# Indirect transfers from GpSimd for the token rows of the experts' places

## The chip, the cores and the metric

One core of one Trainium2 chip runs the kernel. The metric is the device time of one execution in microseconds (us). Three executions of the kernel before took 1635.54, 1635.93 and 1630.93 us, median 1635.54 us.

## What is computed

Two layers of a trunk work on 384 tokens of 1024 features (128 of a prompt, 256 of a sample). Layer 0 has an RG-LRU and a gated DeltaNet mixer, layer 1 a gated linear attention mixer. Each layer ends with a mixture of 16 experts of which every token uses two. All is float32. The part that the change touches is the mixture:

```python
def _moe(h, router_w, router_b, w_gate, w_up, w_down):
    s = jax.nn.sigmoid(jnp.einsum('btd,de->bte', h.astype(F32), router_w.astype(F32)))
    ...
    _, top_idx = lax.top_k(jnp.where(in_group, sel, -jnp.inf), TOP_K)
    ...
    hid = jax.nn.silu(jnp.einsum('btd,edf->btef', h, w_gate)) * jnp.einsum('btd,edf->btef', h, w_up)
    hid = hid * gates[..., None].astype(h.dtype)
    return jnp.einsum('btef,efd->btd', hid, w_down)
```

## The kernel before

The five engines run programs of their own and meet at semaphores. SyncE (SP) issues nearly all loads. Weights come in units of 1 MB (128 partitions of 8 KB) into a ring of 6 slots; during the experts another 6 slots in `work` join them, so that two experts (6 units each) are held at a time.

**Mixer of layer 0.** Its heads are worked in two groups, g = 0 and 1. In each, SP loads 32 units (`group_unit`, L539); units 12 to 31 hold the modulation weights that TensorE (PE) multiplies in `modulate_units` (L617) between the steps of the scan. After unit 21 SP stores the two states (L550). In group 0 alone it then issues 22 copies of 256 KB (BLANKS, L554) from a block of zeros in HBM into the tensor `x_slots`, which clears it; units 22 to 31 are queued behind them on SP.

**Places of the experts.** The router's result is turned on VectorE (DVE) into an order of the experts: experts 0 and 1 come first, the others by their number of tokens. The work goes over 16 places p. Places 0, 1, 3, 6, 9 and 12 are wide, 128 rows of 1024 features; the other ten are narrow, 64 rows. A narrow place's rows are cut in halves of 512 features, laid on partitions 0 to 63 and 64 to 127. `x_slots` and `y_slots` in HBM have 1408 rows, 128 or 64 for each place. If an expert has more tokens than its place, a dense path runs instead (it did not run here).

**Order of the work.** In `experts` (DVE, from L2346) a few constants are made (L2348 to L2351), and `route` (from L2265) starts when the router's sigmoid on ScalarE (ACT, L1588) is there. It counts the tokens, and writes `flag` (does all fit) and `slot_ids` (each token's two rows). `order_experts` writes `expert_at`, by which SP picks the weights of p = 2 and on. Then DVE makes the selection matrices by which PE gathers places 0 and 1 with matmuls (`gather`, L1038), and GpSimd (POOL) scatters all tokens' rows to `x_slots` with six indirect transfers (`place_tokens`, L1800). For p from 2 on ACT loads the place's rows from `x_slots` (`load_x`, L1619 and L1621), two transfers for each place, PE transposes them (`turn_x`, L1091), and projects them (`project_wide` L1050, `project_narrow` L1068); after the down projection (`down_wide` L1101, `down_narrow` L1113) ACT copies the result to `y_tok` and stores it in `y_slots` (`store_y`, L1646 and L1648), again two transfers for each place. All rows of a place are moved, used or not. At the end POOL fetches each token's two results with six indirect transfers (`fetch_results`, L1812), and PE weighs and adds them (L1161, L1162).

Here is how many tokens the places have, worked out from the reference's inputs and its router. Layer 0, p = 0 to 15: 82, 52, 47, 97, 43, 36, 94, 35, 35, 85, 27, 26, 56, 23, 16, 14. Layer 1: 42, 65, 50, 73, 49, 47, 68, 45, 44, 61, 42, 39, 54, 37, 32, 20. Each sums to 768 of the 1408 rows.

Of the kernel before, what the change touches and what calls it, by code (L numbers as in the profile page):

```python
# [12 lines left out]
P = 128  # L13
D = 1024
KD = D // P
# [9 lines left out]
DK = 128  # L25
E, DE = 16, 512
GLA_H, GLA_V = 4, 256
# [125 lines left out]
def build(nc, ws, vec, const, x_in, rw_in, tail_in, tail2_in, w2_in, lruw_in, s_gdn, s_gla, y_out, st_lru, st_gdn,  # L153
# [7 lines left out]
    with ctx:  # L161
# [17 lines left out]
        flag = ctx.enter_context(nc.sbuf_tensor("flag", [P, 10 + E], mybir.dt.int32))  # L179
        slot_ids = flag[:, 4:10]  # L180
        expert_at = flag[:, 10:10 + E]
        x_slots = nc.dram_tensor("x_slots", [ROWS, D], F32)[:, :]
        y_slots = nc.dram_tensor("y_slots", [ROWS, D], F32)[:, :]
        work = sb("work", [P, WORK])
# [125 lines left out]
        upper, places = tk(P), tk(CAP)  # L310
        logits = tk(T)
# [196 lines left out]
        def _(sp):  # L508
# [53 lines left out]
            def stream_experts(layer):  # L562
# [7 lines left out]
                sp.wait_ge(routed, 4 * layer + 4)  # L570
# [29 lines left out]
            sp.wait_ge(stored, 16 * (BLANKS + 1) + 16 * (KD // 2))  # L600
# [4 lines left out]
        def _(pe):  # L605
# [384 lines left out]
            def experts(layer):  # L990
# [19 lines left out]
                pe.wait_ge(routed, 4 * layer + 1)  # L1010
# [9 lines left out]
                pe.wait_ge(routed, 4 * layer + 2)  # L1020
# [6 lines left out]
            def picked(layer):  # L1027
# [58 lines left out]
                def turn_x(p):  # L1086

                    pe.wait_ge(x_tok_loaded[p % 2], (p // 2) * 32 + 224 * layer)
# [83 lines left out]
            def dense(layer):  # L1172

                phase = f"moe{layer}"
                with pe.Fori(0, E // 2) as ep:
# [56 lines left out]
                pe.sem_inc(x_turned, 32)  # L1232
# [121 lines left out]
        def _(act):  # L1354
# [229 lines left out]
            def experts(layer):  # L1584
# [9 lines left out]
                act.wait_ge(routed, 4 * layer + 2)  # L1594
# [6 lines left out]
            def picked(layer):  # L1601
# [12 lines left out]
                def load_x(p):  # L1614
                    n = p % 2
                    for half in range(2):
                        src = x_rows[RANK_AT[p]][:, half * 512:(half + 1) * 512]
                        if p in WIDE_AT:
                            act.dma_start(x_tok[n][:, half * 512:(half + 1) * 512], src).then_inc(x_tok_loaded[n], 16)  # L1619
                        else:  # L1620
                            act.dma_start(x_tok[n][half * NARROW:(half + 1) * NARROW, 0:512], src)\  # L1621
                                .then_inc(x_tok_loaded[n], 16)

# [7 lines left out]
                def store_y(p):  # L1631
                    n = p % 2
                    act.wait_ge(y_tok_stored[n], p // 2 * 32 + (32 + 288 * layer))
# [8 lines left out]
                    act.wait_ge(p_y_read, 2 * p + 3 + 33 * layer)  # L1642
                    for half in range(2):
                        dst = y_rows[RANK_AT[p]][:, half * 512:(half + 1) * 512]
                        if p in WIDE_AT:
                            act.dma_start(dst, y_tok[n][:, half * 512:(half + 1) * 512]).then_inc(y_tok_stored[n], 16)  # L1646
                        else:
# [3 lines left out]
                x_rows = [x_slots[ROW_AT[r]:ROW_AT[r + 1]] for r in range(E)]  # L1651
                y_rows = [y_slots[ROW_AT[r]:ROW_AT[r + 1]] for r in range(E)]
                act.sem_inc(p_y_read, 1)
                for n in range(2):
                    act.sem_inc(y_tok_stored[n], 32)
                take_x(0, bank[0:2])
                take_x(1, bank[5:7])
                act.wait_ge(x_scattered, 96 + 96 * layer)
                for p in range(2, 4):
                    load_x(p)  # L1660
                silu(0)
                for p in range(E):
# [8 lines left out]
                    if p + 4 < E:  # L1671
                        load_x(p + 4)
# [4 lines left out]
            def dense(layer):  # L1677
                for n in range(2):
                    act.sem_inc(y_tok_stored[n], 288)
                    act.sem_inc(x_tok_loaded[n], 224)  # L1680
# [75 lines left out]
        def _(pool):  # L1756
# [36 lines left out]
            def place_tokens(layer):  # L1793

                pool.wait_ge(stored, 16 * (BLANKS + 1))
                pool.wait_ge(htok_read, layer + 1)
                pool.wait_ge(routed, 4 * layer + 3)
# [6 lines left out]

            def fetch_results(layer):

                pool.wait_ge(x_scattered, 96 + 96 * layer)
                for b in range(2):
                    pool.wait_ge(y_tok_stored[b], 288 * (layer + 1))
# [8 lines left out]
            place_tokens(0)  # L1818
            fetch_results(0)
# [14 lines left out]

            place_tokens(1)
            fetch_results(1)


        @block.vector
        def _(dve):  # L1840
# [424 lines left out]
            def route(layer):  # L2265
# [35 lines left out]
                dve.wait_ge(routed, 4 * layer + 1)  # L2301
# [17 lines left out]
                dve.wait_ge(routed, 4 * layer + 2)  # L2319
# [11 lines left out]
                dve.wait_ge(routed, 4 * layer + 3)  # L2331

            def order_experts(layer):
# [10 lines left out]
                dve.wait_ge(routed, 4 * layer + 4)  # L2344

            def experts(layer):  # L2346
# [4 lines left out]
                line(V.tensor_tensor_scan(places, ones, ones, 0.0, ALU.mult, ALU.add))  # L2351
                route(layer)
# [7 lines left out]
            def picked(layer):  # L2360

                for e in range(2):
                    for t in range(NT):
                        last = TS(sel[e][:, t, :], places, rank[:, t, e:e + 1], None, ALU.is_equal)
                    last.then_inc(sel_done, 1)
                for k, hot in enumerate((rt_o1, rt_o2)):
# [31 lines left out]
            def dense(layer):  # L2398
                for t in range(NT):
                    dve.wait_ge(y_back[t], 32 * (layer + 1))  # L2400
# [250 lines left out]
```

## Time and profile before

| what | us or share |
|---|---|
| three executions, median | 1635.54 |
| the profiled execution, its own time | 1626.42 |
| its span, first to last instruction | 1624.6 |
| PE busy | 1453.6 (89%) |
| DVE busy, ACT busy, POOL busy | 480.9, 481.1, 149.8 |
| mean share of the 16 DMA engines, q1 (SP's loads) | 49.8% |
| the same, q10 (ACT's transfers) | 4.4% |
| the same, q0 (POOL's indirect transfers) | 2.1% |

The chain of work that ended last is 69% PE and 10% DMA. The experts of layer 0 take the stretch from about 663 to 985 us of the span, those of layer 1 from about 1273 to 1597 us.

### The profile page before, as it was taken

How to read it: one execution, taken by the hardware profiler on the slowest of the kernel's cores; microseconds unless marked ns; L12 is line 12 of the kernel's file. 1: busy time of each engine (PE TensorE's matmuls, PEld its weight loads, DVE VectorE, ACT ScalarE, POOL GpSimd, SP SyncE). 2: the span in 40 equal slices, each digit the busy share in tenths (PEclk: the TensorE clock that was granted, in tenths of full speed). 3: DMA queues.
4: the chain of work that ended last, by engine and by line, in shares of the span. 5: the costliest groups of instructions: out<-in, count | busy, mean ns of one | idle time of the engine just before them, and what ended most of it. 6: DMA issues, size and time to landing. Idle time of an engine off the chain costs nothing.

```text
span 1624.6 us, 18141 instructions
## 1 busy us (share of the span) xinstructions
PE 1453.6 (89%) x7056; PEld 851.5 (52%) x7056; DVE 480.9 (30%) x1200; ACT 481.1 (30%) x866; POOL 149.8 (9%) x206
## 2 busy tenths in 40 slices
PE   5999998899999799599999986999999599999984
PEld 2556566556567555354333325577775354333334
DVE  3566733365763200500000003644322500000002
ACT  2575521375533200311111113532331311111112
POOL 0000043000025000100000001033330100000001
PEclk9998988998998899699999997889999799999998
DMA  9321239721136710858999975104023759999973
GB/s 367 133 84 45 86 127 341 305 97 52 57 114 266 303 53 26 339 178 360 399 402 409 403 298 207 56 14 168 10 95 103 285 185 360 399 397 405 403 301 123
DMA packets 65465, 355.61 MB, mean 219 GB/s; under 512 B 7968, under 2 KB 8224, under 8 KB 28256
## 3 DMA queue, kind: packets, MB, share of 16 engines
q1 hardware_dynamic: 48032, 317.68, 49.8%
q10 hardware_dynamic: 13888, 24.13, 4.4%
q0 software_dynamic: 3456, 12.58, 2.1%
q8 instruction: 60, 0.98, 0.2%
q14 instruction: 29, 0.24, 0.0%
HBM read 332.86 MB, written 27.27 MB: 222 GB/s over the span
## 4 chain that ended last, share of the span: by engine, by line
PE 69%; DMA 10%; ACT 8%; DVE 6%; issue 3%; SPq 2%; ACTq 0%; POOL 0%; DVEq 0%; POOLq 0%
PE bank L821 12%; PE bank L1050 10%; DMA ring<-ws 6%; PE bank L1068 5%; PE bank L1101 5%; PE bank L984 5%; PE bank L1265 4%; DMA work<-ws 3%; PE bank L1113 3%; PE bank L617 3%; PE bank L1341 2%; PE bank L1276 2%; PE bank L1038 2%; PE bank L1286 1%; SPq L554 1%
## 5 line engine op out<-in xcount | busy, mean ns | idle before, releaser
L821 PE MATMUL bank<-hT,ring 128*128 128x384 f32 x768 | 261.9, 497 | 0.0
L821 PEld LDWEIGHTS bank<-hT,ring 128*128 128x128 f32 x768 | 146.6, 195 | 96.5 <-issue 6.1
L1050 PE MATMUL bank<-ring,work 128*128 128x512 f32 x192 | 93.9, 644 | 11.3 <-DMA ring<-ws 11.2
L2381 DVE TENSOR_TENSOR work<-bank,work 128x512 f32<-128x512 f32 x12 | 8.3, 693 | 310.6 <-PE bank L1050 310.6
L1050 PE MATMUL bank<-work 128*128 128x512 f32 x192 | 88.8, 615 | 5.5 <-DMA work<-ws 5.5
L984 PE MATMUL bank<-mix,ring 128*128 128x384 f32 x256 | 85.1, 497 | 6.8 <-DVE mix L2250 6.8
L1265 PE MATMUL bank<-hT,ring 128*128 128x384 f32 x256 | 86.3, 498 | 2.4 <-ACT work L1701 1.4
L617 PE MATMUL bank<-ring,small 128*32 128x256 f32 x768 | 55.2, 437 | 29.0 <-DMA ring<-ws 21.8
L2383 DVE TENSOR_TENSOR work<-bank,work 64x512 f32<-64x512 f32 x20 | 13.7, 684 | 218.4 <-ACT work L1629 189.4
L1068 PE MATMUL bank<-work 128*64 128x512 f32 x320 | 74.1, 596 | 3.6 <-DMA work<-ws 3.6
L1050 PEld LDWEIGHTS bank<-ring,work 128*128 128x128 f32 x192 | 38.3, 205 | 65.1 <-issue 50.6
L1629 ACT ACTIVATE work<-bank 64x512 f32<-64x512 f32 x20 | 11.9, 596 | 203.8 <-PE bank L1068 203.8
L984 PEld LDWEIGHTS bank<-mix,ring 128*128 128x128 f32 x256 | 49.7, 195 | 41.8 <-DVE mix L2250 6.9
L1068 PE MATMUL bank<-ring,work 128*64 128x512 f32 x320 | 70.9, 595 | 0.0
L1265 PEld LDWEIGHTS bank<-hT,ring 128*128 128x128 f32 x256 | 49.6, 195 | 37.8 <-ACT work L1701 2.5
L1050 PEld LDWEIGHTS bank<-work 128*128 128x128 f32 x192 | 37.0, 196 | 56.0 <-issue 48.8
L1812 POOL DMA_INDIRECT mix<-y_slots,flag x12 | 12.0, 999 | 580.3 <-DMA y_slots<-work 577.2
L1983 DVE SCALAR_TENSOR_TENSOR work<-work,small 128x387 f32<-128x387 f32 x64 | 39.8, 622 | 78.0 <-ACT work L1482 75.9
L617 PEld LDWEIGHTS bank<-ring,small 128*32 128x32 f32 x768 | 25.2, 123 | 53.1 <-issue 29.9
L1068 PEld LDWEIGHTS bank<-work 128*64 128x64 f32 x320 | 22.8, 137 | 53.6 <-issue 45.5
L1377 ACT ACTIVATE hT<-xT 128x384 f32<-128x384 f32 x24 | 11.8, 518 | 122.4 <-DVE xT L2259 86.0
L1068 PEld LDWEIGHTS bank<-ring,work 128*64 128x64 f32 x320 | 22.3, 137 | 47.4 <-issue 47.2
(392 smaller groups left out, 2289.3 us busy)
## 6 DMA issues: line engine op xcount, KB each, us to landing
ring<-ws SPq DMA_DIRECT2D x192, 1024.0 KB, 9.6
work<-ws SPq DMA_DIRECT2D x96, 1024.0 KB, 13.8
y_slots<-work ACTq DMA_DIRECT2D x24, 256.0 KB, 5.9
x_slots<-s_gla SPq DMA_DIRECT2D x22, 256.0 KB, 5.2
work<-x_slots ACTq DMA_DIRECT2D x40, 128.0 KB, 6.8
y_slots<-work ACTq DMA_DIRECT2D x40, 128.0 KB, 7.7
work<-x_slots ACTq DMA_DIRECT2D x16, 256.0 KB, 8.2
xT<-x_in SPq DMA_DIRECT2D x2, 1536.0 KB, 9.8
```

What stands on the lines that cost most here:

```text
L617: last = mm(out[j:j + 32], cs[:, k, :], w[:, :, k, :], start=(k < 4), stop=(k >= 4))
L821: last = mm(bank[b % 2][:, 0:T], w[:, b % 2, k, :], hT[:, k, :], start=(k == 0), stop=(k == KD - 1))
L984: last = mm(bank[m % 2][:, 0:T], w[:, k, :], mix[:, k, :], start=(k == 0), stop=(k == 2 * KD - 1))
L1038: last = mm(bk[half][:, m * CAP:(m + 1) * CAP], htok[:, t, f * P:(f + 1) * P], sel[e][:, t, :], start=(t == 0), stop=(t == NT - 1))
L1050: last = mm(bank[2 + kind][:], xg[p % 2][:, k, :], w[:, k % 4, :], start=(k == 0), stop=(k == KD - 1))
L1068: last = mm(out, x[:, k % 4, k // 4, :], w[:, k % 4, :], start=(k == 0), stop=(k == KD - 1))
L1101: last = mm(bank[5 + half][:], hidT1[:, j * P:(j + 1) * P], w[:, j % 2, half * 512:(half + 1) * 512], start=(j == 0), stop=(j == 3))
L1113: last = mm(bank[5][half * NARROW:(half + 1) * NARROW], hidT1[:, j * NARROW:(j + 1) * NARROW], w[:, j % 2, half * 512:(half + 1) * 512], s ...
L1265: last = mm(bank[2 * i + m][:, 0:T], w[:, m, k, :], hT[:, k, :], start=(k == 0), stop=(k == KD - 1))
L1276: last = mm(bank[4 + t // 2][:, t % 2 * 256:t % 2 * 256 + 256], hT[:, k, t * P:(t + 1) * P], w[:, k, :], start=(k == 0), stop=(k == KD - 1))
L1341: last = mm(bank[m % 2][:, 0:T], w[:, m % 2, k, :], mix[:, k, :], start=(k == 0), stop=(k == KD - 1))
L1983: link(STT(a, x[:, n:n + 387], w[:, n:n + 1], a, ALU.mult, ALU.add), g * CONV)
```

## The change

Loads and stores of token rows leave ACT for POOL. A new DVE routine `token_rows` writes for each place and partition the row that it has in `x_slots`, or, beyond the place's count of tokens, a number that is out of bounds; the indirect transfers take these numbers and leave out what is out of bounds. Each place has one load and one store, with rows of 4 KB in a wide place and of 2 KB in a narrow one, where it was two of each with rows of 2 KB. POOL waits for its scatters and for the row numbers, loads p = 2 and 3, and then for each p waits for `x_turned` before it loads p + 4, and for `p_y_read` before it stores p. Since rows are now left out, `x_tok` is set to zero once per layer, and `y_slots` is cleared like `x_slots`, with 22 copies of 256 KB in group 1.

```diff
-                if g == 0:
-                    zeros, blank = s_gla[GLA_H], x_slots.rearrange("(p r) d -> p (r d)", p=DK)
-                    for r in range(BLANKS):
-                        sp.dma_start(blank[:, r * 512:(r + 1) * 512], zeros.rearrange("p a b -> p (a b)"))\
-                            .then_inc(stored, 16)
+                zeros, blank = s_gla[GLA_H], (x_slots, y_slots)[g].rearrange("(p r) d -> p (r d)", p=DK)
+                for r in range(BLANKS):
+                    sp.dma_start(blank[:, r * 512:(r + 1) * 512], zeros.rearrange("p a b -> p (a b)"))\
+                        .then_inc(stored, 16)
...
-                    act.wait_ge(p_y_read, 2 * p + 3 + 33 * layer)
-                    for half in range(2):
-                        dst = y_rows[RANK_AT[p]][:, half * 512:(half + 1) * 512]
-                        if p in WIDE_AT:
-                            act.dma_start(dst, y_tok[n][:, half * 512:(half + 1) * 512]).then_inc(y_tok_stored[n], 16)
-                        else:
-                            act.dma_start(dst, y_tok[n][half * NARROW:(half + 1) * NARROW, 0:512])\
-                                .then_inc(y_tok_stored[n], 16)
...
-                    if p + 4 < E:
-                        load_x(p + 4)
                     store_y(p)
...
+            def rows_of(p, tokens, slots, halves):
+
+                ids = bass.IndirectOffsetOnAxis(ap=row_ids[:, RANK_AT[p]:RANK_AT[p] + 1], axis=0)
+                if p in WIDE_AT:
+                    return tokens[p % 2], slots, ids, ROWS - 1
+                return tokens[p % 2][:, 0:512], halves, ids, 2 * ROWS - 1
+
+            def load_x(p):
+
+                dst, src, ids, most = rows_of(p, x_tok, x_slots, x_halves)
+                pool.indirect_dma_start(dst, None, src, ids, bounds_check=most, oob_is_err=False)\
+                    .then_inc(x_tok_loaded[p % 2], 16)
+
+            def store_y(p):
+
+                src, dst, ids, most = rows_of(p, y_tok, y_slots, y_halves)
+                pool.indirect_dma_start(dst, ids, src, None, bounds_check=most, oob_is_err=False)\
+                    .then_inc(y_tok_stored[p % 2], 16)
+
+            def move_tokens(layer):
+
+                pool.wait_ge(x_scattered, 96 + 96 * layer)
+                pool.wait_ge(routed, 10 * layer + 10)
+                for p in range(2, 4):
+                    load_x(p)
+                for p in range(E):
+                    if p + 4 < E:
+                        pool.wait_ge(x_turned, 2 * p + 6 + 32 * layer)
+                        load_x(p + 4)
+                    pool.wait_ge(p_y_read, 2 * p + 3 + 33 * layer)
+                    store_y(p)
...
+                L(TS(row_counts, counts, 0.0, None, ALU.add))
...
+            def token_rows(layer):
+
+                def step(n, op):
+                    op.then_inc(routed, 1)
+                    dve.wait_ge(routed, 10 * layer + 4 + n)
+
+                step(1, TT(ex_cmp, bcm(ex_rank, E), bc3(ex_ids, E), ALU.is_equal))
+                step(2, TT(ex_cmp, ex_cmp, bcm(row_counts, E), ALU.mult))
+                step(3, V.tensor_reduce(ex_key, ex_cmp, AX.X, ALU.add))
+                step(4, TT(ex_key, row_of, ex_key, ALU.is_gt))
+                step(5, STT(ex_key, ex_key, 65536.0, row_at, ALU.mult, ALU.add))
+                TS(row_ids, ex_key, 0.0, None, ALU.add).then_inc(routed, 1)
+                dve.wait_ge(routed, 10 * layer + 10)
...
                 line(V.tensor_tensor_scan(places, ones, ones, 0.0, ALU.mult, ALU.add))
+                own_row, own_half, row_w, row_n = (row_col[:, n:n + 1] for n in range(4))
+                for n in range(2):
+                    line(V.memset(x_tok[n], 0.0))
+                line(TT(gate_diag[:, 0, :], ident, places, ALU.mult))
+                line(V.tensor_reduce(own_row, gate_diag[:, 0, :], AX.X, ALU.add))
+                line(TS(own_half, own_row, NARROW + 0.5, None, ALU.is_ge))
...
                 route(layer)
```

Where the diff has "..." after `own_half`, eight more such small operations of at most 16 columns make `row_of` and `row_at`, each waiting for the one before it. In the path `picked`, `token_rows` is called between the selection matrices and the gates. The counts of the semaphore `routed` go from 4 to 10 a layer.

## Rows read from the trace of the kernel before

**Rows 1.** The page, DMA queues: packets, MB, share of 16 engines' span.
```profile
q10 hardware_dynamic: 13888, 24.13, 4.4%
q0 software_dynamic: 3456, 12.58, 2.1%
```
**Rows 2.** Windows: busy us (instructions) of PE, PEld, DVE, ACT, POOL; clock; DMA share; GB/s.
```profile
755.00:960.00 205.00, 190.64 (x700) 75.40 (x700) 8.24 (x12) 29.70 (x55) 0.00 (x0) 0.98 1.02 406
1363.00:1570.00 207.00, 193.84 (x701) 75.86 (x701) 8.25 (x12) 29.70 (x55) 0.00 (x0) 0.97 1.02 404
```
**Rows 3.** DMA queues from 755 to 960 us: packets, MB, share of 16 engines.
```profile
q1 hardware_dynamic: 10336, 75.31, 90.6%
q10 hardware_dynamic: 4572, 7.89, 11.0%
```
**Rows 4.** Waits, 690 to 985 us: waiter, releaser, us in total, times, longest.
```profile
PE bank L1050 <- DMA ring<-ws: 5.4, 2, 2.8
...
PE bank L1050 <- DMA work<-ws: 3.0, 1, 3.0
...
PE bank L1068 <- DMA work<-ws: 2.4, 2, 1.8
```
**Rows 5.** Timeline of PE around 800 us: start, us, line, [idle before, releaser].
```profile
797.67 3.70 PE L1050 MATMUL bank<-ring,work 128*128 128x512 f32 x8
...
803.97 5.40 PE L1050 MATMUL bank<-ring,work 128*128 128x512 f32 x8 [2.60 <-DMA ring<-ws]
```
**Rows 6.** Chain that ended last, groups 0 and 1 of the mixer: start, us, what.
```profile
241.14 1.98 PE bank L862 x16
...
299.48 2.79 PE bank L972 x8
...
500.65 1.98 PE bank L862 x16
...
552.93 2.79 PE bank L972 x8
```
**Rows 7.** Timeline of SP in the same two groups.
```profile
249.66 14.82 SPq L554 DMA_DIRECT2D x_slots<-s_gla  x22
...
510.87 31.68 SPq L539 DMA_DIRECT2D ring<-ws  x10
```
**Rows 8.** Timeline of DVE before `route`, layer 0 and layer 1.
```profile
663.35 0.37 DVE L2351 TENSOR_TENSOR_SCAN work<-cst 128x128 f32<-128x128 f32 x1
...
666.73 0.21 DVE L2270 TENSOR_TENSOR work<-work,vecs 128x48 f32<-128x48 f32 x1 [3.01 <-ACT work L1588]
...
1273.57 0.37 DVE L2351 TENSOR_TENSOR_SCAN work<-cst 128x128 f32<-128x128 f32 x1
...
1276.30 0.21 DVE L2270 TENSOR_TENSOR work<-work,vecs 128x48 f32<-128x48 f32 x1 [2.36 <-ACT work L1588]
```
**Rows 9.** Groups by line and form, DVE: xcount | busy us, mean ns | idle before.
```profile
L2470 DVE TENSOR_TENSOR work<-work 128x128 f32<-128x128 f32 x24 | 6.9, 286 | 0.1
...
L1959 DVE MEMSET work<- 128x256 f32 x2 | 0.5, 272 | 0.0
...
L2350 DVE MEMSET work<- 128x51 f32 x2 | 0.2, 101 | 0.0
```
**Rows 10.** Timeline of the last place and the fetch, layer 0.
```profile
969.85 3.65 PE L1113 MATMUL bank<-work 128*64 128x512 f32 x16 [2.15 <-ACT work L1668]
...
974.25 1.10 ACTq L1648 DMA_DIRECT2D y_slots<-work  x2
...
978.02 1.04 POOL L1812 DMA_INDIRECT mix<-y_slots,flag  x1 [287.73 <-DMA y_slots<-work]
```
**Rows 11.** Timeline, layer 0: the last write of `slot_ids` and POOL's first scatter.
```profile
681.55 0.17 DVE L2327 TENSOR_SCALAR flag<-work 128x3 int32<-128x3 f32 x1
...
682.70 1.22 POOL L1800 DMA_INDIRECT x_slots<-mix,flag  x1 [153.67 <-DVE flag L2327]
```
**Rows 12.** The source line of the fetch (L1812), from issue to landing.
```profile
DMA to landing us min/median/max: 4.3/5.5/6.2
```

More of the change, by code:

```diff
@@ L178, in build @@
         WORK = 25342
-        flag = ctx.enter_context(nc.sbuf_tensor("flag", [P, 10 + E], mybir.dt.int32))
+        flag = ctx.enter_context(nc.sbuf_tensor("flag", [P, 10 + 2 * E], mybir.dt.int32))
         slot_ids = flag[:, 4:10]
         expert_at = flag[:, 10:10 + E]
+        row_ids = flag[:, 10 + E:10 + 2 * E]
         x_slots = nc.dram_tensor("x_slots", [ROWS, D], F32)[:, :]
         y_slots = nc.dram_tensor("y_slots", [ROWS, D], F32)[:, :]
+        x_halves, y_halves = (a.rearrange("r (h d) -> (r h) d", h=2) for a in (x_slots, y_slots))
         work = sb("work", [P, WORK])
@@ L310, in build @@
         upper, places = tk(P), tk(CAP)
+        row_at, row_of, row_counts, row_col = tk(E), tk(E), tk(E), tk(4)
         logits = tk(T)
@@ L569, in stream_experts @@
                     sp.dma_start(slots[i], ws[UNIT0[phase] + i]).then_inc(loaded[i], 16)
-                sp.wait_ge(routed, 4 * layer + 4)
+                sp.wait_ge(routed, 10 * layer + 4)
                 for p in range(2, E):
@@ L1008, in experts @@
                 last.then_inc(router_done, 1)
-                pe.wait_ge(routed, 4 * layer + 1)
+                pe.wait_ge(routed, 10 * layer + 1)
                 for t in range(NT):
@@ L1019, in experts @@
                 pe.wait_ge(htok_read, layer + 1)
-                pe.wait_ge(routed, 4 * layer + 2)
+                pe.wait_ge(routed, 10 * layer + 2)
                 full = pe.value_load(flag[0:1, 0:1])
@@ L1086, in turn_x @@
                 def turn_x(p):
-                    pe.wait_ge(x_tok_loaded[p % 2], (p // 2) * 32 + 224 * layer)
+                    pe.wait_ge(x_tok_loaded[p % 2], (p // 2) * 16 + 112 * layer)
                     for half in range(2 if p in WIDE_AT else 1):
@@ L1593, in experts @@
                 last.then_inc(htok_read, 1)
-                act.wait_ge(routed, 4 * layer + 2)
+                act.wait_ge(routed, 10 * layer + 2)
                 full = act.value_load(flag[0:1, 0:1])
@@ L1632, in store_y @@
                     n = p % 2
-                    act.wait_ge(y_tok_stored[n], p // 2 * 32 + (32 + 288 * layer))
+                    if layer or p > 1:
+                        act.wait_ge(y_tok_stored[n], p // 2 * 16 + 128 * layer)
                     if p in WIDE_AT:
@@ L1793, in place_tokens @@
             def place_tokens(layer):
-                pool.wait_ge(stored, 16 * (BLANKS + 1))
+                pool.wait_ge(stored, 16 * (2 * BLANKS + 1))
                 pool.wait_ge(htok_read, layer + 1)
-                pool.wait_ge(routed, 4 * layer + 3)
+                pool.wait_ge(routed, 10 * layer + 3)
                 for t in range(NT):
@@ L1803, in place_tokens @@
                             .then_inc(x_scattered, 16)
+            def rows_of(p, tokens, slots, halves):
[22 more added lines that the diff above has]
+                    store_y(p)
             def fetch_results(layer):
[L1807 removed]
                 for b in range(2):
[L1809 removed]
+                    pool.wait_ge(y_tok_stored[b], 128 * (layer + 1))
                 for t in range(NT):
@@ L2300, in route @@
                 TT(rt_m, rt_o1, rt_o2, ALU.add).then_inc(routed, 1)
-                dve.wait_ge(routed, 4 * layer + 1)
+                dve.wait_ge(routed, 10 * layer + 1)
                 L(TT(rt_a, rt_m, rt_s, ALU.mult))
@@ L2318, in route @@
                 L(STT(slot_base, ex_rank, float(NARROW), slot_base, ALU.mult, ALU.add))
-                dve.wait_ge(routed, 4 * layer + 2)
+                L(TS(row_counts, counts, 0.0, None, ALU.add))
+                dve.wait_ge(routed, 10 * layer + 2)
                 L(TS(rt_b, rank[:, :, 0:E], CAP + 0.5, float(ROWS), ALU.is_ge, ALU.mult))
@@ L2330, in route @@
                 last.then_inc(routed, 1)
-                dve.wait_ge(routed, 4 * layer + 3)
+                dve.wait_ge(routed, 10 * layer + 3)
             def order_experts(layer):
@@ L2343, in order_experts @@
                 TS(expert_at, ex_key, 1024.0, None, ALU.add).then_inc(routed, 1)
-                dve.wait_ge(routed, 4 * layer + 4)
+                dve.wait_ge(routed, 10 * layer + 4)
+            def token_rows(layer):
[9 more added lines that the diff above has]
+                dve.wait_ge(routed, 10 * layer + 10)
             def experts(layer):
@@ L2365, in picked @@
                     last.then_inc(sel_done, 1)
+                token_rows(layer)
                 for k, hot in enumerate((rt_o1, rt_o2)):
@@ L2398, in dense @@
             def dense(layer):
+                token_rows(layer)
                 for t in range(NT):
```

33 lines of the change are left out of this document (12 added, 21 removed).

## The prediction

> **What bounds the kernel now.** I read the page's DMA queues first, then the windows of the two expert stages, then who waits for whom in them, and then the chain of waits around the lines that the diff touches. ACT's queue, with the loads and stores of token rows, takes 4.4% of the DMA engines' time over the span and POOL's indirect transfers 2.1% [rows 1]. That mean hides the stage that counts. In each layer there is a stretch of some 205 us, from place 2 to the last weights, in which the 16 DMA engines are busy all the time (share 1.02) and move 404 to 406 GB/s [rows 2]. In it SP's weights take 90.6% of their time and ACT's token rows 11.0% [rows 3]. PE is nearly as busy, 190.64 of 205 us [rows 2]. It waits 5.4 + 3.0 + 2.4 = 10.8 us for weights in layer 0 [rows 4], and after a wait of 2.60 us the next eight matmuls take 5.40 us where eight others took 3.70 [rows 5]; with three such waits (two in the first of rows 4, one in the second) that is 3 x 1.7 = 5.1 us more. So the stretch ends with the DMA engines, and PE alone would be 10.8 + 5.1 = 16 us shorter a layer. Taking work from the DMA engines there is worth something, up to 16 us a layer.
>
> **Part 1, the rows left out (gain).** In the stretch lie the loads of p = 6 to 15 and the stores of p = 2 to 13. Their places have 832 + 1024 = 1856 rows of 4 KB (7.6 MB; the window shows 7.89 [rows 3]). By the counts of tokens 1015 of them are used in layer 0 and 1051 in layer 1. ACT's rows cost 0.110 x 205 = 22.5 us of each DMA engine, which has 1856 x 4 / 16 = 464 KB of them: 1 us for 20.6 KB. If the rows left were spread evenly, 841 x 4 / 16 = 210 KB and 201 KB would fall away on each engine, 10.2 + 9.8 = 20 us in two layers.
>
> But a weight unit has landed only when the last of its 16 engines is done, so the stretch goes by the busiest engine, and the used rows are the first ones of each place, on low partitions. An indirect transfer has 3456 / 24 = 144 packets [rows 1], 16 x 9: eight rows and one end packet for each engine. Which eight, no row shows. If an engine has eight neighbouring partitions, the first one keeps all its 464 KB, since no place has fewer than 8 tokens: gain 0. If rows are dealt in turn (partition modulo 16), the busiest engine keeps 296 KB in layer 0 and 304 in layer 1, by the counts: 168 + 160 = 328 KB, 16 us. Rows of 4 KB help a little either way: POOL's 3072 of them took 0.021 x 1624.6 x 16 / 3072 = 178 ns each, ACT's 11,780 rows of 2 KB 97 ns each [rows 1], so a wide row costs 8% less; half of what is left is wide, some 0.9 us a layer, 1.7 in all. The ends are 2 us (eight neighbours) and 17 us (in turn), with 21 beyond for an even spread. No row is nearer to one, so I take the middle of the two dealings, 9 us.
>
> **Part 2, clearing `y_slots` (loss).** The trace has this part already, in group 0. SP spends 14.82 us on the 22 copies [rows 7] with units 22 to 31 behind them. In group 1, without them, it goes on at 510.87. From the same step to the same step, L862 to L972, group 0 takes 299.48 - 241.14 = 58.34 us and group 1 takes 552.93 - 500.65 = 52.28 [rows 6]. After the change group 1 issues what group 0 does: +6.1 us on the chain. Queued behind the copies is also the second load of `xT` and the weights of `about`; both keep their distance to PE's last unit, so nothing more. The ends are 0 (PE had other cover) and 8.
>
> **Part 3, DVE before `route` (loss).** After the scan of L2351, DVE waits for ACT's sigmoid 3.01 us in layer 0 and 2.36 in layer 1 [rows 8]. New there, each waiting for the one before: two memsets of 1024 columns, a product and a sum over 128 columns, nine operations of at most 16 columns. The memset of 256 took 272 ns and that of 51 took 101 [rows 9], 0.83 ns a column, so 0.91 us for 1024, 0.95 with the step between. The product is 0.29 [rows 9], 0.32 with the step, and I give the sum the same. The small ones I put at 0.2 us each with the step, a little under the 0.21 of the 48 columns in [rows 8]. Sum: 1.9 + 0.65 + 1.8 = 4.4 us, which is 1.4 over the cover in layer 0 and 2.0 in layer 1. `row_counts` adds 0.2 a layer on DVE's way to the selection matrices. PE waits for these before `gather`, so it all counts: 1.4 + 2.0 + 0.4 = 3.8 us, between 2.5 and 5. `token_rows` (six operations, some 2 us) lies beside `gather` and the first projections: nothing; without that cover it would be 4 us in two layers.
>
> **Part 4, ACT's issues and the tail.** At the last place PE waits 2.15 us for ACT's copy [rows 10], which stands behind ACT's own store of p = 14 (its two issues take 1.1 us); that wait shrinks by 1.1. Against it, the last store now goes by POOL. Today the issue starts at 974.25 and the fetch 3.77 us later, at 978.02 [rows 10]. POOL starts an indirect transfer 0.98 us after its releaser (681.72 to 682.70 [rows 11]), and a fetch lands in 4.3 us at least [rows 12], with 512 KB, of which 1.3 us is data at 406 GB/s [rows 2]; the last store has less than 100 KB, 0.2 us. So it lands after 1.0 + 3.2, and POOL needs its 1.0 again: 5.2 us, +1.4. With the 1.1 back: 0.3 a layer, which I call 0; the ends are -2 and +3 for both. Elsewhere a place takes some 17 us, the transfers are issued one or two places ahead, and POOL has nothing else there, so a landing later by a few us is hidden.
>
> **Sum.** -9 + 6.1 + 3.8 + 0 = +0.9 us. The profiled execution took 1626.42 us, 9 less than the median of 1635.54. I carry the difference over to the median: 1636.5 us.
>
> **The rivals.**
> *Even spread.* The rows left are dealt so that all engines gain, 16 to 21 us. For it: eight packets an engine fit any dealing. Against it: rows are used from the lowest partition on. Time: 1635.5 + 9.9 - 18 = 1627.5. Chance 0.30.
> *Low partitions on one engine (slower).* An engine has eight neighbours, the first keeps every row, 2 us are gained and parts 2 and 3 stand: +8, 1643.5 us. It decides as soon as each place has 8 tokens, and here each has 14 at least. Chance 0.14.
> *Fours of neighbours.* An engine has two fours of partitions 32 apart. The busiest then keeps 392 KB in layer 0 and 448 in layer 1: 72 + 16 = 88 KB, 4.3 us, with the wide rows 6. Time: 1635.5 + 9.9 - 6 = 1639.5, within what can't be told from no change. Chance 0.20. The Trainium skill, DMA: Bandwidth & Descriptors, "The descriptor swizzle", says that a transfer to 128 partitions gives each engine two fours of partitions 32 apart; it says it of plain transfers, and no row here shows it for indirect ones.
> *The rows are moved all the same.* An index out of bounds could still be a packet; every index of the scatters and fetches before was in bounds (12.58 MB = 24 x 128 rows of 4 KB [rows 1]), so no row shows what one costs. Then only the wide rows gain: +8 and more with the longer tail, 1645. Chance 0.08.
>
> **How the numbers follow.** The forecast of 1636.5 has 0.28. Its own range is 1632 to 1641. A measurement can tell some 0.3% (5 us) from no change. Faster by more: most of the even spread, 0.28, and 0.02 of the forecast: 0.30. Slower by more: 0.12 of the neighbours, 0.08 of the rows moved, 0.07 of the fours and the forecast with a dear tail: 0.27. Within it 0.43. The range goes from 1624 (even spread with 21 us and a cheap clearing) to 1645 (neighbours, dear tail).
>
> **What would show it.** L862 to L972 of group 1 at 58 us shows part 2. `route` starting 1.4 and 2.0 us after the sigmoid shows part 3. POOL's queue in the stretch must carry 4.2 MB and not 7.6, else the rows are not left out. The main step stands or falls with PE's waits for weights: near 0 with a DMA share well below 1 says an even spread; waits almost as long as now with a mean share of 0.95 say one busy engine. I would be wrong if transposes (L1091) waited for POOL's loads.

## The result, and the profile after

The changed kernel takes 1621.21 us in the median of 20 executions, the kernel before 1635.0 us in 20 executions of the same comparison. The ratio is 0.9928, with a 95% interval of 0.9912 to 0.9944, so the change makes the kernel 11.8 us faster (9 to 14 by the interval; the two medians alone lie 13.8 apart). The forecast was no difference (+0.9 us), and the range ended at 1624. The profiled execution took 1616.13 us (span 1614.3), against 1626.42 (1624.6) before. In the code after, the lines of the matmuls are two higher: `gather` L1040, wide L1052, narrow L1070, down L1103 and L1115; L862 and L972 are L864 and L974.

The chain that ended last, with the step from which both groups of the mixer were measured [rows 6], start, us, what:

```profile
241.45 1.98 PE bank L864 x16
...
299.79 2.79 PE bank L974 x8
...
497.48 1.98 PE bank L864 x16
...
521.83 12.58 DMA ring<-ws
...
555.63 2.79 PE bank L974 x8
```

SP's timeline in group 1 [rows 7]:

```profile
505.99 14.99 SPq L556 DMA_DIRECT2D y_slots<-s_gla  x22
521.03 24.22 SPq L542 DMA_DIRECT2D ring<-ws  x10
```

Group 1 now takes 555.63 - 497.48 = 58.15 us as group 0 does (58.34), where it took 52.28. The weights behind SP's 22 copies are issued 15 us later and PE waits for them.

DVE's timeline before `route`, layer 0 [rows 8, 9]; the last row is the first of `route`:

```profile
666.58 0.37 DVE L2372 TENSOR_TENSOR_SCAN work<-cst 128x128 f32<-128x128 f32 x1
667.23 0.91 DVE L2375 MEMSET work<- 128x1024 f32 x1 [0.28 <-DVE work L2372]
668.42 0.91 DVE L2375 MEMSET work<- 128x1024 f32 x1 [0.28 <-DVE work L2375]
669.37 0.29 DVE L2376 TENSOR_TENSOR work<-cst,work 128x128 f32<-128x128 f32 x1
...
671.78 0.23 DVE L2386 TENSOR_SCALAR work<-work 128x10 f32<-128x10 f32 x1
672.04 0.21 DVE L2276 TENSOR_TENSOR work<-work,vecs 128x48 f32<-128x48 f32 x1
```

From the scan to `route` it takes 5.46 us, in layer 1 as well; it took 3.38 and 2.73. No wait for ACT's sigmoid is left: DVE is late.

The stretch of the experts [rows 2 to 5]. First the queues from 755 to 960 us (packets, MB, share of 16 engines), then that window (as rows 2), then PE's waits for weights from 690 to 985 us (us, times, longest), and PE at the start of `gather`, at its longest wait and at the last narrow projections:

```profile
q1 hardware_dynamic: 10656, 77.60, 92.6%
q0 software_dynamic: 2352, 4.38, 5.6%
```
```profile
755.00:960.00 205.00, 194.96 (x725) 77.62 (x725) 8.93 (x13) 31.29 (x58) 23.35 (x23) 1.00 0.98 400
```
```profile
PE bank L1052 <- DMA ring<-ws: 2.5, 3, 1.6
PE bank L1052 <- DMA work<-ws: 1.8, 2, 1.6
PE bank L1070 <- DMA work<-ws: 1.8, 2, 1.3
```
```profile
691.09 9.09 PE L1040 MATMUL bank<-work,mix 128*128 128x128 f32 x60 [8.70 <-DVE work L2399]
...
855.74 3.70 PE L1052 MATMUL bank<-work 128*128 128x512 f32 x8 [1.61 <-DMA work<-ws]
...
954.93 3.65 PE L1070 MATMUL bank<-work 128*64 128x512 f32 x14 [1.34 <-DMA work<-ws]
```

The same ends of the stretch in the kernel before:

```profile
685.57 13.94 PE L1038 MATMUL bank<-work,mix 128*128 128x128 f32 x96 [8.49 <-DVE work L2364]
...
958.94 3.65 PE L1068 MATMUL bank<-work 128*64 128x512 f32 x14 [1.80 <-DMA work<-ws]
```

The token rows are 4.38 MB where they were 7.89; more weights land in the same 205 us (77.60 MB for 75.31). PE waits 2.5 + 1.8 + 1.8 = 6.1 us, where it waited 10.8, and the eight matmuls after the longest wait take 3.70 us, where it was 5.40 [rows 5]: the granted clock of these is 1.00 (855.7 to 859.4 us), and was 0.69 (803.9 to 809.4 us of the kernel before). I measure the stretch from the first matmul of `gather` (here 691.09) to the end of the last narrow projection (954.93 + 3.65): 267.49 us, before 277.02 (685.57 to 958.94 + 3.65). In layer 1 it is 269.08 after 277.19.

The tail, layer 0 [rows 10]:

```profile
964.55 3.65 PE L1115 MATMUL bank<-work 128*64 128x512 f32 x16 [0.86 <-ACT work L1646]
...
968.33 0.60 ACT L1634 ACTIVATE work<-bank 128x512 f32<-128x512 f32 x1 [4.04 <-PE bank L1115]
...
969.71 0.97 POOL L1794 DMA_INDIRECT y_slots<-work,flag  x1 [3.93 <-ACT work L1634]
972.85 1.04 POOL L1816 DMA_INDIRECT mix<-y_slots,flag  x1 [2.17 <-DMA y_slots<-work,flag]
```

PE's wait for ACT is 0.86 us, where it was 2.15. From the end of the stretch to the next mean square it takes 31.25 us (before 31.38) and in layer 1 30.73 (before 32.83).

So the two profiled executions differ by: clearing +5.9, DVE's head +2.3 and +2.75 (from the matmuls of the last norm to `gather` it took 36.37 and 35.71 us, now 38.65 and 38.46), stretches -9.5 and -8.1, tails -0.1 and -2.1. That is -8.9 of the -10.3 in the spans; the other 1.4 lie in the mixers, -2.7 in the first and +1.3 in the second, which the change touches only by the clearing, counted above. The 11.8 us of the ratio are 2.9 more than these parts; where they come from is not shown.

### The profile page after: what moved, and what is told of

Read it like the earlier page. It is cut to its first block, busy times and chain, and to the rows that moved or that the text cites. A ratio compares the mean times of both kernels' runs of the same rounds, so it can differ in the third digit from the quotient of the medians.

```text
span 1614.3 us, 18199 instructions
## 1 busy us (share of the span) xinstructions
PE 1444.1 (89%) x7056; PEld 852.4 (53%) x7056; DVE 493.0 (31%) x1240; ACT 481.0 (30%) x866; POOL 210.9 (13%) x266
## 4 chain that ended last, share of the span: by engine, by line
PE 67%; DMA 12%; ACT 7%; DVE 7%; issue 3%; SPq 3%; POOL 0%; ACTq 0%; DVEq 0%; POOLq 0%
PE bank L823 12%; PE bank L1052 9%; DMA ring<-ws 7%; PE bank L1070 5%; PE bank L986 5%; PE bank L1103 5%; PE bank L1267 4%; DMA work<-ws 4%; PE bank L1115 3%; PE bank L1343 2%; PE bank L619 2%; PE bank L1278 2%; SPq L556 2%; PE bank L1040 2%; PE bank L1288 1%
## 5 line engine op out<-in xcount | busy, mean ns | idle before, releaser
L1052 PE MATMUL bank<-ring,work 128*128 128x512 f32 x192 | 85.9, 599 | 5.1 <-DMA ring<-ws 5.1
L1052 PE MATMUL bank<-work 128*128 128x512 f32 x192 | 85.5, 596 | 3.7 <-DMA work<-ws 3.7
L1070 PE MATMUL bank<-work 128*64 128x512 f32 x320 | 74.5, 597 | 4.1 <-DMA work<-ws 4.1
L1070 PE MATMUL bank<-ring,work 128*64 128x512 f32 x320 | 72.5, 596 | 0.0
L1052 PEld LDWEIGHTS bank<-ring,work 128*128 128x128 f32 x192 | 35.4, 190 | 54.2 <-issue 46.6
L1052 PEld LDWEIGHTS bank<-work 128*128 128x128 f32 x192 | 35.9, 190 | 52.4 <-issue 47.2
L1788 POOL DMA_INDIRECT work<-x_slots,flag x28 | 28.5, 1017 | 268.2 <-PE bank L1093 259.3
L1794 POOL DMA_INDIRECT y_slots<-work,flag x32 | 32.4, 1011 | 222.2 <-ACT work L1630 115.0
L1070 PEld LDWEIGHTS bank<-work 128*64 128x64 f32 x320 | 24.9, 137 | 52.5 <-issue 42.8
## 6 DMA issues: line engine op xcount, KB each, us to landing
ring<-ws SPq DMA_DIRECT2D x192, 1024.0 KB, 10.3
```

Of the source, the lines that this page charges most:

```text
L1052: last = mm(bank[2 + kind][:], xg[p % 2][:, k, :], w[:, k % 4, :], start=(k == 0), stop=(k == KD - 1))
L1070: last = mm(out, x[:, k % 4, k // 4, :], w[:, k % 4, :], start=(k == 0), stop=(k == KD - 1))
L1794: pool.indirect_dma_start(dst, ids, src, None, bounds_check=most, oob_is_err=False)\
```

## The experiments

Single executions of one kernel lie over 20 us apart (eleven of e11: 1605.32 to 1626.98), so most readings are of the stretch, not of the time. The expectations on record measure it to the *start* of the last narrow projections as the trace groups them; the table gives it to their *end*, some us more and steadier, since that start hangs on whether PE waits there. "Weights" is what SP's queue q1 moved in two fixed windows inside the saturated part, 780 to 955 us (layer 0) and 1390 to 1560 us (layer 1). They lie a little differently in each kernel's stretch, as `gather` starts between 685.6 and 707.7 us.

| kernel | token rows moved | stretch, layer 0 and 1 | weights, MB |
|---|---|---|---|
| before | all, by ACT | 277.0, 277.2 | 64.05, 61.42 |
| e15, before again | all, by ACT | 276.6, 277.2 | 63.84, 62.21 |
| e13 | all, by ACT, wide in one transfer | 276.1, 280.0 | 63.89, 61.94 |
| e1 | all, by POOL | 275.7, 275.0 | 65.66, 63.68 |
| e14, e1 again | all, by POOL | 274.3, 275.8 | 65.80, 63.59 |
| e3 | half: bit 16 unset | 272.1, 273.3 | 65.52, 63.47 |
| e5 | half: bit 64 unset | 269.8, 272.3 | 65.65, 63.92 |
| after | the used ones | 267.5, 269.1 | 67.32, 64.70 |
| e11 | the used ones, dealt anew | 265.8, 264.2 | 67.71, 66.13 |
| e2 | half: bit 1 unset | 265.2, 265.5 | 67.96, 65.88 |
| e4 | half: bit 32 unset | 265.7, 265.2 | 67.94, 66.05 |
| e6 | half: bit 2 unset | 263.4, 265.2 | 68.07, 66.10 |
| e7 | none | 261.0, 261.3 | 68.60, 66.95 |

**Which engine has which row (e1 to e6).** The theories are the dealings of the prediction: which partitions' rows each of the 16 DMA engines moves. A bit of a partition is named by its worth, so "bit 16 unset" means partitions 0 to 15, 32 to 47 and so on. The edit: a constant column takes the place of the count of tokens.

```diff
-                step(4, TT(ex_key, row_of, ex_key, ALU.is_gt))
+                step(4, TS(ex_key, ex_ids, 0.0, cc("leave"), ALU.mult, ALU.add))
...
+    put("leave", j // 16 % 2)
```

`j` is the partition; the line is for e3, the others have zeros (e1), `j % 2` (e2), `j // 32 % 2` (e4), `j // 64 % 2` (e5), `j // 2 % 2` (e6), ones (e7).

> The changed kernel with no row number out of bounds: POOL moves every row of a place, used or not. The length from the first gather matmul to the start of the last weight's matmuls was 273.4 and 273.5 us in layers 0 and 1 before, 263.8 and 265.4 after the change. Theory (the rows left out are the gain): 272 to 274 again, and the whole 8 to 12 us over the kernel before, since the clearing (5.9) and DVE's new head (5.0) stay. Rival (the gain is that transfers are half as many, with rows of 4 KB, and off ACT's queue): 264 to 266 as after the change, and the whole 12 us under the kernel before.

> Every place moves the rows of even partitions only, 928 of 1856 in the stretch, whatever is used (the output isn't the reference's: half of the token rows are left out). Rows dealt to engines in turn (partition modulo 16): even engines keep all, so the length of e1 stays, 272 to 274 us. Eight neighbours or fours of neighbours to an engine: every engine loses half, 11 us less, 261 to 263. Rows left out are taken off before the rest is dealt: 261 to 263.

> Every place moves only the rows of partitions 0 to 15, 32 to 47, 64 to 79 and 96 to 111 (the output isn't the reference's: half of the token rows are left out). In turn: every engine loses half, 261 to 263 us. Eight neighbours, or fours of neighbours 32 apart: half of the engines keep all, 272 to 274. Left out before the rest is dealt: 261 to 263.

> Every place moves only the rows of partitions 0 to 31 and 64 to 95 (the output isn't the reference's: half of the token rows are left out). In turn: every engine loses half, 261 to 263 us. Fours of neighbours 32 apart: every engine loses one of its two fours, 261 to 263. Eight neighbours: half of the engines keep all, 272 to 274. Left out before the rest is dealt: 261 to 263.

> The changed kernel with row numbers that leave out a fixed half of the rows, those on partitions with bit 64 set (64 to 127); it computes without half of the token rows. The stretch from the start of `gather` to the start of the last matmuls that wait for weights took 270 us with every row moved, 262 with the even partitions, 270 with bit 16 unset and 262 with bit 32 unset. So the engine of a row hangs on its bit 16 and not on bits 1 and 32. Theory A, pairs of neighbours dealt in turn (row // 2 modulo 16: bits 2, 4, 8 and 16): all engines lose half of their rows, stretch 261 to 263. Theory B, fours of neighbours 32 apart (bits 4, 8, 16 and 64): eight engines keep every row, stretch 269 to 271.

> As the run with bit 64, but the rows left out are those on partitions with bit 2 set (2, 3, 6, 7, and so on); it computes without half of the token rows. Theory A, pairs of neighbours dealt in turn: eight engines keep every row, stretch 269 to 271 us in both layers. Theory B, fours of neighbours 32 apart: all engines lose half, stretch 261 to 263.

The queues of e1, e3 and e4 from 780 to 955 us, and the window of e3 and e4 (its last two numbers are the DMA share and GB/s). All rows by POOL (e1):

```profile
q1 hardware_dynamic: 9008, 65.66, 92.0%
q0 software_dynamic: 1859, 6.31, 9.0%
```

Half of them, bit 16 unset (e3):

```profile
780.00:955.00 175.00, 166.24 (x611) 66.94 (x609) 7.56 (x11) 25.52 (x47) 19.39 (x19) 0.99 0.97 393
```
```profile
q1 hardware_dynamic: 8997, 65.52, 92.1%
q0 software_dynamic: 1931, 3.20, 4.8%
```

Half of them, bit 32 unset (e4):

```profile
780.00:955.00 175.00, 170.00 (x638) 68.06 (x636) 8.25 (x12) 27.22 (x51) 19.33 (x19) 1.00 1.00 408
```
```profile
q1 hardware_dynamic: 9332, 67.94, 94.9%
q0 software_dynamic: 2005, 3.41, 5.2%
```

e3 and e4 move the same amount of rows, half of e1's. With bit 32 unset the weights gain 2.3 MB over e1; with bit 16 unset they gain nothing (65.52 for 65.66) and the mean DMA share falls to 0.97. So with bit 16 some engines keep all their rows, and the weights go at their pace; with bit 32 all engines lose half. The table has the same two levels for the others: bits 1, 2 and 32 give 67.9 to 68.1 MB in layer 0, bits 16 and 64 give 65.5 and 65.7. An engine's eight rows thus differ in bits 1, 2 and 32, and bits 4, 8, 16 and 64 are left to name one of 16 engines (4 and 8 weren't tried; that follows if bits of the row decide). Rows dealt in turn fall with e2 and e6, eight neighbours with e4, pairs of neighbours (theory A of e5 and e6) with e5 and e6. What stays is two fours of neighbours 32 apart.

The semaphores bear it out. A unit of weights counts up its semaphore 16 times as it lands. In e3 and e5 the ninth of these counts comes 1.8 and 2.6 us behind the eighth on average (units that landed from 780 to 955 us), as if eight engines were late, in e1 and e4 0.04 and 0.13 us. From the first to the last of the 16 it is 3.0 us in the changed kernel, 2.2 in e1 and 1.8 in e4.

This is the grouping of the Trainium skill, DMA: Bandwidth & Descriptors, "The descriptor swizzle", engine 8 * (partition >> 6) + ((partition >> 2) & 7), written there of a 1 MiB transfer to 128 partitions, without a word on indirect ones. These runs agree for indirect ones, as to which rows share an engine; the engines' numbers they don't show.

The lengths were not quite as expected: e3 and e5 lie 3.3 us a layer below e1 and e14 (means 271.9 and 275.2), though the weights flow no faster in the window. The whole of e1 took 1634.51 us in the median of ten, 1.0016 of the kernel before (interval 0.9984 to 1.0049), where the theory had 8 to 12 us more than before: moving all rows by POOL is itself a gain, which the experiments e13 to e16 below look into.

**No rows (e7).**

> The changed kernel with every index of the places' loads and stores out of bounds: no token row is moved after the scatters, so that the kernel computes without the rows of places 2 to 15, while POOL still issues all 30 transfers a layer. If the stretch goes by the DMA engines as long as these are full, it falls until PE's own work sets it: with every row moved it was 270.4 us in layer 0 with 12.1 us of waits for weights, so 258; with the even rows 262.4 with 4.4 us of waits. I expect 257 to 260 in both layers with waits below 2 us. If a stretch near 262 is what the transfers' issue or landing costs whatever they carry, it stays at 262.

The stretch is 261 us (by the expectation's measure 257.7 in layer 1; in layer 0 PE doesn't wait before the last narrow projections, so that start can't be told). The 12.1 us of waits that the expectation names are 9.9 in the trace of e1 (690 to 985 us). This is what remains of PE's waits for weights in layer 0:

```profile
PE bank L1053 <- DMA work<-ws: 1.3, 1, 1.3
```

POOL's transfers as such cost the stretch nothing that shows. The whole of the token rows is worth 14 us a layer by POOL (275.2 to 261.1) and 16 by ACT (277.0), which is the 16 us that the prediction named as PE's most; PE then sets the end.

**The same rows, dealt anew (e11, e12).** The edit lays a place's rows on the partitions so that consecutive ones go to different fours:

```diff
+    b = [j // 2 ** n % 2 for n in range(7)]
+    put("wide", 1.0 + b[2] + 2 * b[3] + 4 * b[4] + 8 * b[6] + 16 * b[0] + 32 * b[1] + 64 * b[5])
+    put("narrow", 1.0 + b[2] + 2 * b[3] + 4 * b[4] + 8 * b[0] + 16 * b[1] + 32 * b[5])
...
-                line(STT(row_n, own_half, -float(NARROW), own_row, ALU.mult, ALU.add))
+                line(TS(row_of[:, 2:len(WIDE_AT)], ex_ids[:, 2:len(WIDE_AT)], 0.0, cc("wide"), ALU.mult, ALU.add))
+                line(TS(row_n, cc("narrow"), 0.0, None, ALU.add))
...
```

> The changed kernel with the same rows moved, but a place's rows laid on the partitions in another order (two constant columns in place of the plain count; places 0 and 1 keep theirs, since `gather` fills them): rows 0 to 7 of a narrow place go to eight different groups of four partitions, and so on, so that by fours of neighbours 32 apart (the dealing that the runs with bits 1, 2, 4's neighbours 16, 32 and 64 point to) the busiest engine has 282 and 290 KB of rows in the stretch in place of 392 and 448, the mean being 254 and 263 as before. Two more small operations in DVE's head, 0.4 us in all. Theory, the busiest engine sets the stretch: it falls from some 265 us (263.4 to 269.2 in the eight such stretches seen) to the 262 of the even halves, 6 us in two layers, so 1621.2 - 6 + 0.4 = 1615.6 us, a ratio to the kernel before of 0.989. Rival, what counts is the number of rows that are moved in all, and the dealing hardly does: no gain, 1621.6 us, ratio 0.993.

> The version with late clears, early head and no clearing of `x_tok` (1605.33 us, ratio 0.985), with the same new order of rows. Theory, the busiest engine sets the stretch: 6 us less, 1599 us, ratio 0.981. Rival, only the number of rows counts: 1605 us, ratio 0.985.

The stretches of e11 are 265.8 and 264.2 us, those of e12 265.3 and 264.8: the 265.0 of the even halves, 3.3 below the mean of 268.4 in the changed kernel and its variants (eight stretches: the changed kernel, e8 with 267.1 and 269.8, e9 with 267.4 and 270.2, e10 with 266.8 and 269.1). Most of it is layer 1, where the busiest engine had kept 448 KB: 269.6 to 264.5 on average; in layer 0, with 392 KB, it is 267.2 to 265.6, little more than two executions of one kernel differ by. The 16 counts of a unit lie closer, too: 2.0 and 1.6 us from first to last in e11, 3.0 and 3.7 in the changed kernel. So the busiest engine did hold the changed kernel back. The times go the same way (e11 1618.48 us, ratio 0.9907, interval 0.9876 to 0.9938; e12 1601.02 us, 0.9827, 0.9795 to 0.9858), 0.0021 below those of their partners, which by itself the intervals don't settle.

**What is gained with every row still moved (e13 to e16).** From the kernel before to e1 and e14 the stretch falls by 1.8 us a layer (277.0 to 275.2). e13 and e16 leave the rows to ACT; in e13 a wide place is one transfer, in e16 a narrow place is one, too (the loads; the stores are changed likewise):

```diff
-                            act.dma_start(x_tok[n][:, half * 512:(half + 1) * 512], src).then_inc(x_tok_loaded[n], 16)
+                        act.dma_start(x_tok[n], x_rows[RANK_AT[p]]).then_inc(x_tok_loaded[n], 16)
...
+                        act.dma_start(x_tok[n][:, 0:512], x_rows[RANK_AT[p]].rearrange("r (h d) -> h r d", h=2))\
+                            .then_inc(x_tok_loaded[n], 16)
```

> The kernel before with one edit: ACT moves a wide place with one transfer of 128 rows of 4 KB in place of two with rows of 2 KB; the narrow places stay as they are. It asks for the part of the gain that was there with every row moved by POOL (stretch 274.2 us before, 270.4 and 271.4 with all rows by POOL, 3.3 a layer where the forecast had 0.85). Theory A, it is the width of the rows and the number of transfers: the stretch falls to 270 to 272, and ACT's queue takes clearly less than 11.0% of the DMA engines' time in it. Theory B, it is the change of queue and engine (POOL's queue, ACT freed of its issues): the stretch stays at 273 to 275.

> The kernel with every row moved by POOL once more, for another pair of stretches: theory and rival alike 270 to 271.5 us; another value says how far one profile can be trusted.

> The kernel before once more, for another pair of stretches beside 273.9 and 274.5 us: 273 to 275.5.

> The kernel before with ACT moving each place, wide or narrow, in one transfer over all 128 partitions (a narrow place's two halves of 64 partitions in one), every row moved. Measured from the start of `gather` to the end of the last narrow projections, the stretch was 277.0 us in the kernel before (four stretches of 276.6 to 277.2), 278.0 with only the wide places in one transfer, and 275.2 with every row moved by POOL (274.3 to 275.8). Theory A, what POOL's transfers gain with every row moved is that a narrow place is one transfer over 128 partitions: 275 to 276, and 410 to 413 GB/s with the DMA engines full. Theory B, it is the queue or the engine that issues: 277 to 278 and 404 to 406 GB/s.

e14 and e15 repeat their pairs within 1.5 us. e13 gains nothing: 276.1 and 280.0 us, weights as before. In its queue, 780 to 955 us:

```profile
q10 hardware_dynamic: 2944, 6.56, 10.3%
```

The kernel before has 10.9% there for the same 6.56 MB. So the rows cost the DMA engines 10.9% x 175 / 6.56 = 2.91 us for a MB by ACT, 2.75 with wide rows of 4 KB, and 2.50 by POOL (9.0% x 175 / 6.31, e1). Wide rows are the smaller part of it, and the weights don't show it. Whether the rest is the queue or the narrow places' single transfer stays open, since e16 spoils the comparison: it took 1768.43 us with stretches of 341 and 340 us, and PE waits for the loads of token rows themselves (690 to 1050 us):

```profile
PE bank L1091 <- DMA work<-x_slots: 40.5, 5, 14.7
```

The semaphores show why. A wide place's load counts up its semaphore 16 times as it lands, all within 1.2 us in the one issued at 765.53 us. A narrow one counts up twice as it lands, and late: the load issued at 801.02 us at 850.90 and 851.52 us, the one issued at 784.54 at 822.63 and 823.24. So two engines carry it, and not sixteen.

**The losses taken back (e8 to e10).** e8 moves the clearing of `y_slots` on SP's queue, e9 moves DVE's constants ahead of the wait for the out projection. e10 does both, moves the clearing of `x_slots` as well and leaves out the clearing of `x_tok`:

```diff
             stream("about", 1, 8, 0)
+            clear(x_slots)
+            clear(y_slots)
...
+                row_constants()
                 for m in range(KD):
                     dve.wait_ge(out_done, KD + m + 1)
```

> The changed kernel with the 22 copies that clear `y_slots` moved on SP's queue from group 1 of the mixer to behind the loads of the units for `about` (SP is idle there from 592 us of the span to 643, and the DMA engines move nothing from 600 to 640). Theory: the loss of part 2 is only the place of the copies; from L864 to L974 group 1 takes 52.3 us again where the changed kernel took 58.15, and nothing else changes: some 6 us faster than the changed kernel. Rival: the copies cost the same 6 us elsewhere, at the units of the first experts, which SP then issues later: `gather` or the first projections would wait for weights.

> The changed kernel with DVE's constants, the clearing of `x_tok` among them, made before the loop that waits for the out projection, so that `route` starts right behind the router's sigmoid as in the kernel before. From the last norm matmul to `gather` the changed kernel took 38.65 and 38.46 us, the kernel before 36.37 and 35.71. Theory: all but `row_counts` (0.2) is back: 36.6 and 35.9, some 4.6 us in two layers. Rival: the loss is not DVE's (the scatters by POOL or the longer `token_rows`): no change.

> Both moves together, with `x_slots` cleared behind the loads for `about` too, and without the clearing of `x_tok`, whose unused rows then hold what was there before (no row of a result depends on them, since the stores leave them out). From both groups of the mixer 6 us fall away (12), and 4.6 us of DVE's head: 1621 - 16.6 = 1604.5 us, a ratio to the kernel before of 0.982. Rival: 44 copies of 256 KB (11.5 MB, 28 us at 406 GB/s) and the 12 units of the first experts run into each other before `gather`; then less than 12 us come back.

The chain of e8 in group 1 (L870 and L980 are L864 and L974 of after), SP in e8, and SP in e10:

```profile
508.66 1.98 PE bank L870 x16
...
560.93 2.79 PE bank L980 x8
```
```profile
596.65 14.08 SPq L536 DMA_DIRECT2D y_slots<-s_gla  x22
```
```profile
587.08 14.13 SPq L536 DMA_DIRECT2D x_slots<-s_gla  x22
601.25 18.79 SPq L536 DMA_DIRECT2D y_slots<-s_gla  x22
620.09 0.94 SPq L586 DMA_DIRECT2D st_lru<-small  x1
638.31 12.94 SPq L576 DMA_DIRECT2D ring<-ws  x6
```

In e8 group 1 takes 52.27 us again, and from L980 to `gather` it takes 135.1 us where the changed kernel took 135.5: the rival is ruled out, the copies cost nothing in their new place. In e9 the last norm and `gather` are 36.26 and 36.25 us apart (after: 38.65 and 38.46). (One execution of each took 1617.52 and 1622.98 us.) In e10 SP is through with 44 copies at 620 us and issues no weights until 638. From the last step of group 1 to `gather` e10 takes 132.7 us and e9, with its copies in the mixer, 131.8, so the 44 cost at most 0.9 us there. e10 takes 1605.33 us (ratio 0.9848, 0.9812 to 0.9884), where 1604.5 and 0.982 were expected; e12 above is e10 with the rows dealt anew, and the fastest of all.

## Why the prediction was wrong, step by step

*What bounds it.* Right. The 16 us a layer that PE could lose at most are what e7 finds.

*Part 1, the rows left out.* This is the step that failed: -17.6 us in the profiled pair, where the forecast had -9. It has two terms, and both were too small. Moving all rows by POOL's transfers was put at 1.7 us in two layers, for wide rows of 4 KB (8% of the price of all wide rows, though half of the rows were to fall away); e1 and e14 measure 3.6. The width alone doesn't show in the stretch of e13; in the DMA engines' time it is 0.16 of the 0.41 us a MB between ACT and POOL, and what makes the rest is open. The rows left out were put at 7.3, the rest of the 9; from e1 and e14 (275.2) to the changed kernel and its variants (268.4) it is 13.6.

Taking the middle of two dealings was no luck either: neither is the one that the chip has. The fours of neighbours were a rival, with the chance 0.20, and their sum was 4.3 us for the rows and 6 in all, 1639.5 us. So with the dealing known I would have been further off. What failed is the rule under all the sums, that the stretch goes by the rows of the busiest engine at a fixed price. In the saturated window it holds as long as eight engines or all are the busiest: (65.66 + 6.31) / 16 = 4.50 MB for each engine of e1 in 175 us is 25.7 GB/s, and in e3 (65.52 + 2 x 3.20) / 16 gives 25.7 for the eight that keep their rows; with every engine at half, e2, e4 and e6 give 25.5 to 25.6. In the changed kernel a single engine has the most. By the counts it keeps 344 of 416 KB in that window (loads of p = 7 to 15, stores of p = 3 to 13), with its weights 67.32 / 16 + 0.35 = 4.56 MB, 26.1 GB/s; in layer 1 26.2 (400 of 416 KB) against 25.8. An estimate: the lone engine runs 1.3% faster, 2.3 us in 175. In addition the halves with eight full engines show 3.3 us a layer that the weights in the window don't show. Both point to a gain from less traffic as such, beside the busiest engine; how they share the 6.8 us a layer is not settled. The price itself was about right where all engines lose alike: half of the rows, 232 KB of each engine, is 11.3 us at 1 us for 20.6 KB (9.5 us at POOL's 2.50 us for a MB), and e2, e4 and e6 gain 10.2.

Of the slow matmuls after a wait, which I priced at 1.7 us each [rows 5], the long waits of the changed kernel (1.6 us) have none: the granted clock stayed at 1.00 there.

*Part 2, clearing `y_slots`.* Right: +6.1 forecast, +5.9 measured, and e8 takes it back with the place alone.

*Part 3, DVE's head.* The mechanism was right, the size 3.8 where it is 5.0. The memsets take 0.91 us each as forecast, but 0.28 us of idle time stands before each, and the nine small operations take 0.22 each with the step and not 0.20: 5.1 us of new work where the forecast had 4.4. e9 gives back 4.6 of the 5.0 by its two rows (2.4 + 2.2).

*Part 4, the tail.* Forecast 0 between -2 and +3, measured -2.2, just outside. From the end of ACT's last copy (968.33 + 0.60) to the fetch at 972.85 it takes 3.9 us, where I had worked out 5.2, and PE's wait for ACT is 1.3 us shorter. In layer 1 the last down projection was also at a lower clock before (granted 0.70, 5.17 us; now 1.00, 3.65 us).

*The rivals.* The even spread came nearest in time (1627.5), but for the wrong reason: e11 shows that an even spread is yet to be had. Eight neighbours and rows moved all the same are ruled out, by e4 and by q0's 4.38 MB. What the prediction wanted to see for one busy engine (waits almost as long as now, share 0.95) and for an even spread (waits near 0) met in between: 6.1 us and 0.98.

## What to carry to other kernels

Work that DMA engines at their limit no longer have to do is worth its bytes, first by the engine that loses least: here 232 KB less on each engine gave 10.2 us a layer, with PE's own work setting the end at 16. When rows are left out by index, deal the used ones over the fours of partitions; that cost two constant columns and two small DVE operations and gave 3.3 us a layer more, most of it where the busiest engine had kept most. And what a change must clear or prepare belongs where its queue is idle: 22 copies cost 5.9 us between the units of the mixer, and 44 cost at most 0.9 us where SP had nothing else to issue.

## What the runs showed of the hardware that was not expected

An index out of bounds moves no data, but the packets stay: POOL's queue has 2128 of them with 7.34 MB in e1 (775 to 965 us, 9.6% of the engines' time) and 2128 with 0.01 MB in e7 (780 to 960 us, 0.7%). A narrow place as one plain transfer from ACT with its two halves as the outer dimension (e16) went by two DMA engines and kept PE waiting up to 14.7 us for its rows, where two transfers of 64 partitions, one for each half, kept it waiting not at all (each counts up its semaphore 16 times).
